# Mixer's end of a hybrid decoder layer on eight cores: own buffers for the last tile's rows, no barrier before the sample scan, states and carried rows transposed elsewhere and wider

## The diff under test

Buffers: the four row blocks of the last prompt tile get four X1 buffers (XBL) and a second pair of product buffers (S3, S4), loaded together; PSO, XDT, XDD lie elsewhere, and the normalised y has a buffer of its own (YNB). Barrier: `all_done` at the scan is dropped on all engines, and single waits take its place. Moved into steps 34 to 42: the transposes and copies of the prompt's state and carried rows, B's transpose (`sample_btr`), the products XDD and XDT (`sample_x`), the first mask and the first spread; the first state's cast goes from POOL to ACT. The samples' carried rows are turned in 6 batches (at most 96 columns a piece) in place of 20.

```diff
+    XBL = [a.get([128, 1024]) for _ in range(4)]
+    S3 = a.get([128, 512]); S4 = a.get([128, 512])
-    CARRIED = ([("prh", 0)] + [("prc", q) for q in range(2)] + [("psc", q) for q in range(8)] + [("srh", q) for q in range(2)]
-               + [("src", q) for q in range(2)] + [("ssc", q) for q in range(8)])
+    CARRIED = [("ssc", q) for q in range(4)] + [("src", 0), ("srh", 0)]
+    PSTATE_STEP = 34
     def carried(b):
-        n0, n1 = b * len(CARRIED) // 16, (b + 1) * len(CARRIED) // 16
-        return [(n,) + CARRIED[n] for n in range(n0, n1)]
+        n = b // 2
+        return [(n,) + CARRIED[n]] if b % 2 and n < len(CARRIED) else []
...
# PE
+                if i == NU + 1:
+                    sample_btr()
...
+                prompt_out(i - PSTATE_STEP)
...
+        def prompt_out(n):
+            if 0 <= n < 4:
+                p = bank(6, (ACTd, ("pso", n)))
...
+                for ci in range(4):
+                    cc = 4 * n + ci
+                    ins = pe.transpose(p[:, ci * 128:(ci + 1) * 128], S[:, cc // 2, (cc % 2) * 128:(cc % 2) * 128 + 128], ID[:, :])
+            elif n == 4:
...
+                pe.transpose(p[0:96, 0:128], CARX.rearrange("p c t -> p (c t)"), ID[:, :])
+                pe.transpose(p[0:24, 128:256], CARR.rearrange("p c t -> p (c t)"), ID[:, :])
+                pe.transpose(p[0:8, 256:384], HC[:, :], ID[:, :]).then_inc(*PEd.up(("prowp",)))
         def turn_out(n, what, q):
...
-            for ci in range(4):
-                ins = pe.transpose(p[0:CARRIED_COLS[what], ci * 128:(ci + 1) * 128], SRC[what](4 * q + ci), ID[:, :])
+                for ci in range(4):
+                    c0 = 384 * q + 96 * ci
+                    ins = pe.transpose(p[0:96, ci * 128:(ci + 1) * 128], cols[:, c0:c0 + 96], ID[:, :])
...
             to_rows(0)
-            prompt_state()
             for b in range(nq):
...
-        PEd.mark("units")
-        all_done(pe, "units")
         sample_scan()
...
# ACT
+                if i == NU + 1:
+                    first_state()
+                    sample_btm()
...
+                prompt_out(i - PSTATE_STEP)
...
# DVE
         def out_add(t, s):
-            v.wait_ge(*XBd.at(t.i, s))
-            for half, B in enumerate((S1, S2)):
+            v.wait_ge(*XBd.at(t.i, 3 if t.i == 3 else s))
+            X = xrow(t, s)
+            for half, B in enumerate(rpair(t, s)):
...
+                if i == PSTATE_STEP + 4:
+                    sample_x(0, 4)
+                if i == NU - 1:
+                    sample_x(4, 7)
+                if i == NU:
+                    sample_x(7, 8)
+                    spread(0)
...
             def new_state(b):
-                if b == 1:
-                    v.wait_ge(*PSd.at("pss"))
...
# SP (DMA)
-                        q.wait_ge(*PLd.at("mt", tm.i, 6))
-                        xb_load(tm, 0)
+                        if tm.i == 3:
+                            q.wait_ge(*PEd.at("g2", 3, 7))
+                            for s in range(4):
+                                xb_load(tm, s)
+                        else:
+                            q.wait_ge(*PLd.at("mt", tm.i, 6))
+                            xb_load(tm, 0)
...
+                if i == PSTATE_STEP + 4:
+                    q.wait_ge(*ACTd.at("pso", 3))
+                    q.dma_start(out=o_pss.rearrange("(hc q) n -> q hc n", q=128), in_=PSO).then_inc(*PSd.up(("pss",)))
+                if i == PSTATE_STEP + 5:
+                    prompt_rows_out()
+                if i == NU:
+                    q.wait_ge(*PEd.at("p2", 3, 7))
+                    s0_load(2)
...
# row_out: o_ssc, o_src are now written in pieces of 128 floats (512 B)
+            for odd in range(2):
+                for tap in range(3):
+                    r0 = 48 * odd + 16 * tap
+                    q.dma_start(out=dst[:, tap, c * 1024:(c + 1) * 1024].rearrange("b (k two p) -> b k two p", k=4, two=2)[:, :, odd, :],
+                                in_=rows[r0:r0 + 16, :].rearrange("b (k p) -> b k p", k=4))...
...
-        all_done(q, "units")
-        q.wait_ge(*XBOd.now())
-        s0_load(2)
-        q.wait_ge(*ACTd.at("pso", 3))
-        q.dma_start(out=o_pss.rearrange("(hc q) n -> q hc n", q=128), in_=PSO).then_inc(*PSd.up(("pss",)))
```

More of the change, by code:

```diff
@@ L276, in build @@
     Q["YOT"] = a.get([128, 16, 64])
+    a = Arena(after_s - 8192, after_s)
+    Q["XDT"] = a.get([128, 2048], BF16); Q["XDD"] = a.get([128, 2048], BF16)
+    a = Arena(after_s + 11264, after_s + 21504)
+    PSO = a.get([128, 16, 128]); PRO = a.get([128, 512])
+    a = Arena(20480, 40960)
+    XBL = [a.get([128, 1024]) for _ in range(4)]
+    S3 = a.get([128, 512]); S4 = a.get([128, 512])
     STRI, SSA_, SNEG, SSEL = (SC[:, 0:64], SC[:, C_SSA - C_STRI:C_SSA - C_STRI + 64],
@@ L810, in turn_out @@
         def turn_out(n, what, q):
             p = hbank(("row", what, q), ACTd)
-            for ci in range(4):
-                ins = pe.transpose(p[0:CARRIED_COLS[what], ci * 128:(ci + 1) * 128], SRC[what](4 * q + ci), ID[:, :])
-            ins.then_inc(*PEd.up(("rowp", what, q)))
+            if n == 0:
+                pe.wait_ge(*PLd.at("hc", NU - 1))
+            if what == "srh":
+                ins = pe.transpose(p[:, 0:128], HCs.rearrange("p c t -> p (c t)"), ID[:, :])
+            else:
+                cols = (XBCs if what == "ssc" else RGCs).rearrange("p c t -> p (c t)")
+                for ci in range(4):
+                    c0 = 384 * q + 96 * ci
+                    ins = pe.transpose(p[0:96, ci * 128:(ci + 1) * 128], cols[:, c0:c0 + 96], ID[:, :])
@@ L816, in sample_scan, with sample_btr @@
+            ins.then_inc(*PEd.up(("rowp", what, q)))
+        def sample_btr():
+            hbank(("sbtm",), ACTd)
+            pe.wait_ge(*ACTd.at("bt", NU - 1))
+            for g in range(8):
+                ins = pe.transpose(whereb("sbtm")[0:64, g * 128:(g + 1) * 128], BTs[:, g, :], IDB[:, :])
+            ins.then_inc(*PEd.up(("sbtp",)))
         def sample_scan():
             P, nq = 64, 16
-            bank(0, (ACTd, ("sbtm",)))
-            for g in range(8):
-                ins = pe.transpose(BANKB[0][0:P, g * 128:(g + 1) * 128], BTs[:, g, :], IDB[:, :])
@@ L830, in to_rows @@
                     ins.then_inc(*PEd.up(("sttp", b, half)))
[L832 to L838, removed]
             def within(g):
                 p = hbank(("scbs", g), ACTd)
+                if g == 0:
+                    pe.wait_ge(*ACTd.at("ct", NU - 1))
                 pe.matmul(p[0:P, 0:P], BTs[:, g, :], CTs[:, g, :], start=True, stop=True).then_inc(*PEd.up(("scb", g)))
@@ L900, in sample_scan @@
                     cc = half * 8 + ci
-                    ins = pe.transpose(BANKB[4 + half][:, ci * 128:ci * 128 + P], Q["XDD"][0:P, cc * 128:(cc + 1) * 128], IDB[0:P, 0:P])
+                    ins = pe.transpose(BANKB[4 + half][:, ci * 128:ci * 128 + P], Q["YNB"][0:P, cc * 128:(cc + 1) * 128], IDB[0:P, 0:P])
                 ins.then_inc(*PEd.up(("sytp", half)))
@@ L1326, in sample_ee, with prompt_out, first_state, sample_btm @@
             a.activation(out=SEE[0:64, :], in_=where("see")[0:64, 0:64], func=AF.Exp).then_inc(*ACTd.up(("see",), ("took", "see")))
+        def prompt_out(n):
+            if 0 <= n < 4:
+                a.wait_ge(*PEd.at("psop", n))
+                a.activation(out=PSO[:, 4 * n:4 * n + 4, :].rearrange("p a b -> p (a b)"), in_=BANK[6][:, :], func=AF.Copy).then_inc(*ACTd.up(("pso", n)))
+            elif n == 4:
+                a.wait_ge(*PEd.at("prowp"))
+                for k, rows in enumerate((96, 24, 8)):
+                    a.activation(out=PRO[0:rows, k * 128:(k + 1) * 128], in_=BANK[6][0:rows, k * 128:(k + 1) * 128], func=AF.Copy).then_inc(*ACTd.up(("prow",)))
+        def first_state():
+            a.wait_ge(*S0d[0].at(0))
+            a.wait_ge(*PEd.at("px", NU - 1))
+            a.wait_ge(*PEd.at("xtr", NU - 1))
+            a.activation(out=Q["SBF"][0], in_=Q["S0"][0].rearrange("p a b -> p (a b)"), func=AF.Copy).then_inc(*ACTd.up(("sbf", 0)))
+        def sample_btm():
+            a.wait_ge(*PSd.at("prow"))
+            a.wait_ge(*PEd.at("sbtp"))
+            a.activation(out=Q["BTM"][0:64, :], in_=whereb("sbtm")[0:64, :], func=AF.Copy).then_inc(*ACTd.up(("sbtm",), ("took", "sbtm")))
         def sample_scan():
             P, nq = 64, 16
-            a.wait_ge(*PEd.at("sbtp"))
-            a.activation(out=Q["BTM"][0:P, :], in_=BANKB[0][0:P, :], func=AF.Copy).then_inc(*ACTd.up(("sbtm",)))
             def to_rows(b):
+                if b == 0:
+                    a.wait_ge(*DVEd.at("taps", 5 * NU - 1))
+                    a.wait_ge(*PLd.at("car", 5 * NU - 1))
                 for half in range(2):
@@ L1343, in carried_y @@
                              func=AF.Copy).then_inc(*ACTd.up(("yot", b), ("took", "yot", b)))
[L1345 to L1349, removed]
             def within(g):
@@ L1363, in turn_out @@
                     a.wait_ge(*ROd[n % 4].at(n - 4))
```

(76 more changed lines are left out.)

54 lines of the change are left out of this document (21 added, 33 removed).

## The program it belongs to

```
x = x + 0.5 * rmsnorm(swiglu(rmsnorm(x)))          # FFN 1
x = x + rmsnorm(mixer(rmsnorm(x)))                 # the part around the change
x = x + 0.5 * rmsnorm(swiglu(rmsnorm(x)))          # FFN 2

mixer: proj = u @ w_in -> rg_x | rg_gate | ssd_z | ssd_xBC | ssd_dt | gate_rg | gate_ssd
  RG branch : h = scan(conv4(rg_x), carried h0);            y_rg  = h * gelu(rg_gate)
  SSD branch: xs, B, C = silu(conv4(xBC)); dt = softplus(.)
              y, S_new = ssd_scan(xs, dt, A, B, C, S_old)   # S: 32 heads x 64 x 128 per sequence
              y_ssd = grouped_rmsnorm(y * silu(z))
  out = (sigmoid(gate_rg) * (y_rg @ w_rg) + sigmoid(gate_ssd) * (y_ssd @ w_ssd)) @ w_out
outputs: y_prompt, y_sample, and for prompt and samples the new h (o_prh, o_srh), the last three
  conv inputs of RG (o_prc, o_src) and SSD (o_psc, o_ssc), and the SSD state (o_pss, o_sss)
```

## Baseline

| | |
|---|---|
| median of 3 runs | 2710.79 us |
| profiled execution's own time, and span of its slowest core (2) | 2711.97 us, 2710.9 us |
| spans of all cores | 2686.1 to 2710.9 us |
| PE, DVE, ACT, POOL busy, share of the span | 84%, 52%, 47%, 31% |
| mean granted TensorE clock, core 2 | 0.917 |
| sample steps of the mixer | about 1850 to 1995 us |
| last rows of the mixer up to the barrier | about 1995 to 2015 us |
| sample scan | 2015 to about 2163 us |

### Profiler output for the unedited kernel

The page is one execution under the profiler, slowest core; times in us unless marked ns, Lnnn a source line. Parts: engine busy times, 40 slices in busy tenths (PEclk is TensorE's granted clock), DMA queues, the critical chain, the costliest instruction groups (busy, mean ns, idle before and its releaser), DMA issues.

```text
span 2710.9 us, 49119 instructions; the slowest of 8 cores (2686.1 to 2710.9 us)
## 1 busy us (share of the span) xinstructions
PE 2271.2 (84%) x14522; PEld 1206.8 (45%) x14522; DVE 1417.8 (52%) x2255; ACT 1287.4 (47%) x2378; POOL 851.8 (31%) x1493
## 2 busy tenths in 40 slices
PE   5889895995777799988998789977757779999898
PEld 3334342442444455544554445543335544444444
DVE  1132313224887887777878878773446522322212
ACT  2132322123777777766777677765543322221211
POOL 5221212022755554543554344442222210010100
PEclk9999997997988899988999999988875589999999
DMA  9995654478997466555335353246449892121201
GB/s 181 171 142 83 109 71 82 63 135 125 158 137 152 98 136 134 123 137 174 98 120 156 119 168 106 88 148 220 187 165 272 267 308 102 55 78 32 90 1 55
DMA packets 278048, 355.61 MB, mean 131 GB/s; under 512 B 124678, under 2 KB 220942, under 8 KB 271212
## 3 DMA queue, kind: packets, MB, share of 16 engines
q1 hardware_dynamic: 121132, 287.90, 32.5%
q0 software_dynamic: 156656, 64.56, 23.1%
HBM read 365.66 MB, written 98.04 MB: 171 GB/s over the span
## 4 chain that ended last, share of the span: by engine, by line
PE 48%; DVE 16%; issue 11%; DMA 10%; ACT 9%; POOL 4%; SPq 1%; DVEq 1%; ACTq 0%; another core or an unknown queue 0%; POOLq 0%
PE bank L484 10%; PE bank L487 9%; PE bank L514 5%; PE bank L534 4%; DVE arena L1501 4%; PE bank L709 2%; DVE arena L1548 2%; PE bank L681 2%; DMA arena<-wd 2%; DMA arena<-mscr 2%; PE bank L691 2%; PE bank L699 1%; PE bank L550 1%; DMA arena<-xp 1%; ACT arena L1167 1%
## 5 line engine op out<-in xcount | busy, mean ns | idle before, releaser
L1501 DVE SCALAR_TENSOR_TENSOR arena<-arena 128x512 f32<-128x512 f32 (+1 forms) x600 | 451.1, 752 | 94.4 <-ACT arena L1067 26.5
L534 PE MATMUL bank<-arena 128*128 128x512 bf16 (+1 forms) x1920 | 413.1, 365 | 58.4 <-DMA arena<-dtw 19.0
L1472 DVE TENSOR_TENSOR arena<-arena,bank 128x512 bf16<-128x512 f32 x176 | 120.9, 687 | 521.1 <-PE bank L487 502.4
L484 PE MATMUL bank<-arena 128*128 128x512 bf16 x1408 | 343.6, 388 | 37.9 <-DVE arena L1440 9.4
L1005 ACT ACTIVATE arena<-bank 128x512 f32<-128x512 f32 x176 | 104.5, 596 | 488.7 <-PE bank L484 488.7
L487 PE MATMUL bank<-arena 128*128 128x512 bf16 x1408 | 335.1, 381 | 0.0
L514 PE MATMUL bank<-arena 128*128 128x512 bf16 (+1 forms) x1320 | 292.6, 381 | 0.6 <-DVE arena L1440 0.6
L534 PEld LDWEIGHTS bank<-arena 128*128 128x128 bf16 x1920 | 166.4, 103 | 240.0 <-issue 105.7
L484 PEld LDWEIGHTS bank<-arena 128*128 128x128 bf16 x1408 | 136.1, 99 | 201.4 <-issue 53.5
L487 PEld LDWEIGHTS bank<-arena 128*128 128x128 bf16 x1408 | 138.7, 99 | 169.6 <-issue 6.2
L1868 POOL TENSOR_SCALAR rs<-ss 128x1 f32<-128x1 f32 (+2 forms) x134 | 28.1, 209 | 570.4 <-ACT arena L938 391.1
(11 more groups left out here) (251 smaller groups left out, 4033.4 us busy)
## 6 DMA issues: line engine op xcount, KB each, us to landing
arena<-uscr SPq DMA_DIRECT2D x160, 512.0 KB, 6.5
arena<-mscr SPq DMA_DIRECT2D x40, 1280.0 KB, 8.9
arena<-x SPq DMA_DIRECT2D x46, 512.0 KB, 4.6
x<-arena SPq DMA_DIRECT2D x32, 512.0 KB, 5.8
arena<-sss SPq DMA_DIRECT2D x16, 1024.0 KB, 9.2
o_sss<-arena SPq DMA_DIRECT2D x16, 1024.0 KB, 6.2
arena<-xp SPq DMA_DIRECT2D x30, 512.0 KB, 5.0
uscr<-win POOLq DMA_DIRECT2D x48, 256.0 KB, 6.9
```

Of the source, the lines that this page charges most:

```text
L484: ins = pe.matmul(pg[:, :], F["WG"][j][:, k, o:o + 128], F["XNT"][:, k, :], start=k == 0, stop=k == 7)
L534: ins = pe.matmul(p[:, 0:t.T], slot[:, k * 256 + off:k * 256 + off + 128], X[:, k, 0:t.T], start=k == 0, stop=k == 7)
L1472: v.tensor_tensor(out=F["HT"][:, fc, :], in0=F["SG"][fc % 2], in1=BANK[2 * (fc % 2) + 1][:, :], op=ALU.mult).then_inc(*DVEd.up(("ht", ph, ...
L1501: v.scalar_tensor_tensor(out=xc[:, 0:T_], in0=wk[:, kk * sh:kk * sh + T_], scalar=PF[:, base + kk:base + kk + 1], in1=xc[:, 0:T_], op0=ALU ...
```

## Expected

The prediction took the gap before the scan and a loop bound by PE at half clock to set the time. Gap and store wait 29 us, plus loop 8, minus 5 in the steps, made 32 us: 2679 us, range 2662 to 2695.

## Measured

Faster: a run takes 1.0% less time than it did.

The changed kernel takes 2683.27 us (median of 4 runs) against 2709.36 us for the kernel before, timed beside it. The ratio is 0.990, with a 95% interval of 0.9879 to 0.9921, so it is faster by about 1%. The profiled execution took 2685.2 us, and its slowest core (6) spans 2684.1 us.

What follows compares the result with a forecast made beforehand.

Steps and rivals of the forecast that it cites:

- the four terms: Gap before the scan 25 us, prompt state's store wait 4, loop 8, less 5 coming back in the sample steps.
- The three gains: Gap before the scan about 25 us, wait for the prompt state's store 4, loop 8.
- the 5 us that were to come back in the sample steps: Prompt state's transposes (3.4 us), three more for its rows and 6.2 us of DVE products lengthen the steps: about 5 us.
- The gap: Before the scan: four buffers and B, cast, mask and products done in the steps let the first update start earlier: about 25 us.
- the 20 of the forecast: Last tile's block adds: with four buffers, DVE follows PE and ends near 2000 us on the profile's clock.
- The wait for the prompt state's store: Ahead of the second state update: the 6.5 us wait goes, of which 4 us were counted.
- The loop: Scan over the sequences: fewer narrow transposes free up to 17 us of PE; DMA needs about 7.2 us a sequence; 8 us counted.
- the old loop bound by PE: Scan loop before the change: about 7.7 us a sequence, bound by PE at half clock.
- The steps: Sample steps: the prompt state's transposes, three for its rows and DVE's products add to the waits; about 5 us come back.
- The fear that the in-order DMA queue delays the merge weights: Sample steps: merge weights about 8 us late in each of five steps, ending at 2717 us; slower by over 0.2%: 0.04.
- shifted with the scan as forecast: After the loop: what follows, FFN 2 with its weight loads, shifts with the scan.

## Afterwards

### Why the prediction came out as it did

The forecast was 2679 us, 32 less than before; measured are 26 less (2683.27 against 2709.36), inside the range. Direction and the two main mechanisms were right, three of the four terms were mis-sized. The three gains were forecast at 37 us together and are 26.7 in the stretch; that the sum is only 6 us off is in part luck, as the 5 us that were to come back in the sample steps did not come back.

**The main cause.** About 16 of the 27 us come from closing the gap between the last tile's output projection and the scan, and about 10 from fewer turning batches in the loop (6 in place of 23; 11 of the 23 turned the prompt's rows, which now lie in the steps, and the samples' went from 12 to 6). With the single X1 buffer, the barrier and the moved work all put back, the stretch from that projection to FFN 2 took 214.1 us, against 198.4 in the changed kernel and 225.1 in the one before. With only the turning changed in the old kernel (the prompt's carried rows left out) it took 215.1 us. The two experiments, from either side, meet: 15.7 and 10.0 us make 25.7 of the 26.7. How much of the 10 comes from the prompt's rows leaving the loop and how much from the wider pieces was not separated.

**The gap was forecast at 25 us and is 17.4.** The step said that with four buffers DVE follows PE, and that the first state update can start about 20 us after the first output projection. The buffers did end the waits for store and load (the last add starts 9.3 us earlier), and the update follows the last add by 2.7 us instead of 10.8. But it comes at 26.3 us. The casts of the next states on POOL (GpSimd) fall on the last add, whose two instructions take 4.4 us instead of 1.4; with the cast held back the update came 2.9 us earlier. The work that was moved ahead is not free where it went: with it behind the barrier again, the last add started at 20.7 us instead of 22.5 with the barrier alone. And even there the add, its end at 22.1, is later than the 20 of the forecast, since in the code the four blocks share one column for their sums and roots, and each root waits for the add before it.

The Trainium skill, "SBUF — State Buffer", section "Who interferes with whom", says that a DVE instruction with two SBUF inputs contends with a GpSimd instruction that reads SBUF, and one with at most one such input, outside the 2-port perf modes, does not. By that rule the trace agrees: the block add reads two SBUF operands and went from about 0.7 to 2.26 us each beside a cast, while the state update, which reads one of its two from a bank, stayed at 474 ns throughout. The mask, with one SBUF tensor as input, took 1.60 us instead of 0.47 beside a cast; whether it ran in such a mode no run here shows.

**Barrier or buffers.** The forecast counted both in one sum. The barrier alone is worth nothing: put back, the first update came at 26.2 us instead of 26.3, and the time did not rise. One buffer put back alone cost 7.1 us of the stretch, barrier with moved work 2.3, all together 15.7, since moved work fills the waits that the single buffer leaves.

**The wait for the prompt state's store was counted with 4 us and is worth about 1.4.** It stood in the profile with 6.5 us ahead of the second update. With the prompt state left out of the old kernel the first update did not move and the loop shrank by 1.4 us (standard error 0.9), transposes and the store of 1 MB among it; the whole stretch shrank by 2.5 (1.1). The likely reason, not shown by itself, is that loads and PE run ahead while DVE waits there, and the loop gives the time back.

**The loop was forecast at 8 us and gives 7.8, but the wait just named lies in it.** The step was: up to 17 us of PE come free, and DMA, at about 7.2 us a sequence, stops it at 8. Together with the 4 us of the wait the loop was to give 12, and it gives 7.8. It took 7.9 us a sequence before (118.5 / 15) and now takes 7.4 (110.8 / 15), with a DMA share of 1.02; with only half of each new state stored, a quarter less traffic, it took 6.7. So the limit is right, and it holds for the loop as a whole: even at 7.2 us a sequence the loop could not give more than 10.5, so the wait could not come on top. The room was small: the forecast took a DMA share of 0.91 from one core, and the mean of eight was 0.95. What stands beneath the limit was not seen: with a quarter less traffic, the chain over PE and DVE sets 13.7 us a pair of sequences, so even free DMA would give only about 10 us more. The forecast called the old loop bound by PE. Whether a batch's transposes paced it, or ACT's copies and the two banks they share, stays open: 15 batches of transposes alone, put into the changed kernel, added 0.4 us to the loop, while the granted clock rose from 0.50 to about 0.6. In the old kernel six batches in place of 23 brought the loop to the same 110.8 us, but they took all three away together.

**The steps were to cost 5 us and cost about none.** The first output projection of the last tile starts at 1969.5 us, against 1968.5 before, with cores 26 to 28 us apart, so that 1 us is no finding. Over all kernels profiled it is firmer: the three with the prompt's state behind the steps, or without it, start at 1965.1 us on average, the eight with it in the steps at 1965.5, and the six of these with the products there too at 1965.7. Single kernels lie between 1962 and 1970, so 5 us of cost would probably show, 1 or 2 would not. So the transposes of the prompt state and the products went into time in which PE and DVE waited anyway. The fear that the in-order DMA queue delays the merge weights did not come true. (It was priced at 8 us in each of five steps and 2717 us; 40 us on top of 2679 are 2719.)

**Behind the loop** nothing was given back: from its end to FFN 2's first matmul it takes 61.4 us, 62.9 before, and FFN 2 is unchanged (502.8 and 502.7 us), so that it shifted with the scan as forecast.

### What to carry to other kernels

A store-then-load through one buffer at the end of a stage costs a round trip for each block; buffers are the first thing to count there, and a barrier behind them may cost nothing once the last block gates the next stage. Parts of such a change must be undone together as well as alone, since here the losses of 7.1 and 2.3 us alone became 15.7 together. A wait that stands at the head of a loop in the profile is worth its time only if the loop cannot catch up; here 6.5 us shown were worth about 1.4. And two gains in one loop do not add when one limit, here DMA, holds for both.

### What the runs showed of the hardware

- A vector add with two SBUF operands, 128x512 float32, takes 0.7 us alone and 2.26 us beside GpSimd's casts of 128x2048. In the loop another add with two SBUF operands suffers too; the groups by line of the old and the changed kernel have the same instruction with 417 and 950 ns:

```profile
L1786 DVE TENSOR_TENSOR arena<-arena 64x256 f32<-64x256 bf16 x8 | 3.3, 417 | 0.8
```

```profile
L1859 DVE TENSOR_TENSOR arena<-arena 64x256 f32<-64x256 bf16 x8 | 7.6, 950 | 0.9 <-DVE arena L1841 0.2
```

The mean mixes two kinds. Those that start beside no cast take 0.42 us; those that start while a cast of 1.90 us runs end 0.26 to 0.27 us after it, five of eight on this core. The mask, an instruction with one SBUF tensor as input, does the same once (changed kernel, core 6):

```profile
2025.55 1.90 POOL L2282 CAST arena<-arena 128x2048 bf16<-128x2048 f32 x1 [16.81 <-DMA arena<-sss]
2033.44 1.90 POOL L2282 CAST arena<-arena 128x2048 bf16<-128x2048 f32 x1 [6.00 <-DMA arena<-sss]
```

```profile
2026.12 1.60 DVE L1818 TENSOR_SCALAR arena<-arena 64x1024 bf16<-64x1024 bf16 x1
2033.54 2.07 DVE L1859 TENSOR_TENSOR arena<-arena 64x256 f32<-64x256 bf16 x1
```

- Fifteen more batches of transposes in the loop raised the granted clock from 0.50 (1.2 GHz) to between 0.56 and 0.61, a mix of that level and 2.4 GHz. Over the whole loop it was 0.58 to 0.65 on the eight cores, in the changed kernel 0.50 on all, and in the kernel before, with its 23 batches, 0.52 to 0.58. With the fifteen batches PE was busy 36.4 us of 45, as long as without them in a stretch of the same length:

```profile
2071.00:2116.00 45.00, 36.42 (x360) 29.21 (x360) 28.51 (x68) 18.03 (x30) 11.38 (x6) 0.50 1.01 300
```

- With all eight cores loading and storing 1 MB states, the DMA engines of one core moved 282 to 301 GB/s over the changed loop, with a share of 0.98 to 1.05; over the kernels timed here, windows of 50 to 70 us in the loop with a share of 1.0 or more read 267 to 325 GB/s.
